# Deferring the tail of the gated-recurrence combine into the next half-block

## What was changed

Lines of the changed kernel are those of the file before plus 3 (from `trb` on) and other offsets from the combine on; the fences below show them. In passes 2 and 3:

- POOL's gated multiply no longer writes `a2b` in place; it writes a buffer of its own, `lrub[sm][h]`, in the 8 KB that the attention stage used for `r_a`.
- The square (ACT), the sum of squares (PE) and the scale (DVE) are put into a list, `cpend`, and appended by `cflush()` after the next half-block's `stage1` for both directions, ahead of its `stage2a`. `finish_tc` goes into the same list. What is left after the last half-block is flushed after the loop.

The number of instructions and their kinds stay the same; nothing moves in passes 0 and 1, and POOL's order doesn't change.

```diff
--- before.py
+++ after.py
@@ -671,6 +671,9 @@
             xcb = [[R_TMP.alloc([128, 512], BF16) for _ in range(2)] for _ in range(2)]
             lsq = [R_TMP.alloc([128, 512], BF16) for _ in range(2)]
             carry = R_TMP.alloc([128, 8], F32)
+            RA2 = Region(arena, R_OUTS.start + 2 * 16384, R_OUTS.start + 2 * 16384 + 8192)
+            lrub = [[RA2.alloc([128, 512], F32) for _ in range(2)] for _ in range(2)]
+            cpend = []
             trb = [RL.alloc([128, 512], F32) for _ in range(2)]
             rlt = [RL.alloc([128, 512], F32) for _ in range(2)]
             ab = [[RC.alloc([128, 512], F32) for _ in range(2)] for _ in range(2)]
@@ -773,29 +776,31 @@
                              reads=[dkey], writes=[kc])
                     if combine:
                         cur = a2b[sm][h]
+                        lb = lrub[sm][h]
+                        kl = "lrub%d%d" % (sm, h)
                         P.op("pool", lambda e, cc=cc, cur=cur: e.tensor_tensor(
                             out=cur, in0=cur, in1=yst[:, cc, t0:t0 + 512], op=ALU.add),
                             reads=[k2, ("yst", cc, tc)], writes=[k2])
-                        P.op("pool", lambda e, cc=cc, cur=cur: e.tensor_tensor(
-                            out=cur, in0=cur, in1=gg[:, cc, t0:t0 + 512], op=ALU.mult),
-                            reads=[k2, ("gg", cc, tc)], writes=[k2])
-                        P.op("act", lambda e, cur=cur: e.activation(out=lsq[sm], in_=cur, func=AF.Square),
-                             reads=[k2], writes=["lsq%d" % sm])
-                        NL, nlk = NLB[sm]
-                        P.op("pe", lambda e, cc=cc, NL=NL: e.matmul(NL, lhsT=ones_bf, rhs=lsq[sm],
-                                                                    start=(cc == 0), stop=(cc == 3)),
-                             reads=["cm", "lsq%d" % sm], writes=[nlk])
-
-                        def lru_scale(cc=cc, cur=cur, k2=k2):
+                        P.op("pool", lambda e, cc=cc, cur=cur, lb=lb: e.tensor_tensor(
+                            out=lb, in0=cur, in1=gg[:, cc, t0:t0 + 512], op=ALU.mult),
+                            reads=[k2, ("gg", cc, tc)], writes=[kl])
+
+                        def tail(cc=cc, lb=lb, kl=kl):
+                            NL, nlk = NLB[sm]
+                            P.op("act", lambda e: e.activation(out=lsq[sm], in_=lb, func=AF.Square),
+                                 reads=[kl], writes=["lsq%d" % sm])
+                            P.op("pe", lambda e: e.matmul(NL, lhsT=ones_bf, rhs=lsq[sm],
+                                                          start=(cc == 0), stop=(cc == 3)),
+                                 reads=["cm", "lsq%d" % sm], writes=[nlk])
                             P.op("dve", lambda e: e.tensor_scalar(
-                                out=lruT[:, cc, t0:t0 + 512], in0=cur, scalar1=col(PR, C_GLRU + cc),
+                                out=lruT[:, cc, t0:t0 + 512], in0=lb, scalar1=col(PR, C_GLRU + cc),
                                 scalar2=None, op0=ALU.mult),
-                                reads=[k2, "PR"], writes=[("lru", cc, tc)])
-                        if deferred:
-                            deferred.pop()()
-                        deferred.append(lru_scale)
-                while deferred:
-                    deferred.pop()()
+                                reads=[kl, "PR"], writes=[("lru", cc, tc)])
+                        cpend.append(tail)
+
+            def cflush():
+                while cpend:
+                    cpend.pop(0)()
 
             def finish_tc(sm, tc):
                 t0 = tc * 512
@@ -817,6 +822,7 @@
                     ccs = (2 * half, 2 * half + 1)
                     stage1(0, tcs[0], ccs)
                     stage1(1, tcs[1], ccs)
+                    cflush()
                     if p == 0 and half == 0:
                         conv_chunk(1)
                     if p == 0 and half == 1:
@@ -826,8 +832,9 @@
                     stage2b(0, tcs[0], ccs, p == 0, combine)
                     stage2b(1, tcs[1], ccs, p == 0, combine)
                 if combine:
-                    finish_tc(0, tcs[0])
-                    finish_tc(1, tcs[1])
+                    cpend.append(lambda t_=tcs[0]: finish_tc(0, t_))
+                    cpend.append(lambda t_=tcs[1]: finish_tc(1, t_))
+            cflush()
 
             P.barrier(col(scr, 3))
             warm()
```

## What the kernel has to compute

```
r = sigmoid(x @ w_r + b_r);  i = sigmoid(x @ w_i + b_i)
a = exp(-LRU_C * r * softplus(-lam))
h_t = a_t * h_(t-1) + sqrt(1 - a_t^2) * (i * x)_t        # once forward, once reversed
lru_out = (y_fwd + y_bwd) * gelu(gl)
mixed = concat([rms_norm(attn_out, g_attn), rms_norm(lru_out, g_lru)])
h = h + mixed @ w_out                                    # then a SwiGLU FFN with its own residual
```

## The kernel as it stood

| what | value |
|---|---|
| time before, median of 2 runs | 2653.64 us (2651.78 to 2655.49) |
| the profiled execution: its time | 2654.01 us |
| its span (slowest core, core 3) | 2652.5 us; the cores' spans are 2626.7 to 2652.5 |
| busy share of the span | PE 73%, DVE 49%, ACT 45%, POOL 18% |
| stage C, first sequence, passes 2 and 3 (652 to 776 us) | DVE busy 77.47, ACT 70.59, POOL 60.66, PE 20.41 of 124.00 us |
| stage C, second sequence, passes 2 and 3 (1963 to 2087 us) | DVE busy 77.84, ACT 69.93, POOL 60.67, PE 20.42 of 124.00 us |
| stage D, first half of the first sequence (776 to 1060 us) | PE busy 273.07 of 284.00 us |

### Its profile

How to read it: one execution, slowest core, us unless ns; L and a number is a source line. 1 busy time by engine, 2 the same in 40 slices (tenths; PEclk the granted TensorE clock), 3 DMA queues, 4 the chain that set the end, 5 groups by cost and what they waited for, 6 DMA issues and landing times.

```text
span 2652.5 us, 24505 instructions; the slowest of 8 cores (2626.7 to 2652.5 us)
## 1 busy us (share of the span) xinstructions
PE 1937.7 (73%) x8528; PEld 750.6 (28%) x8528; DVE 1299.6 (49%) x1654; ACT 1193.7 (45%) x1642; POOL 476.2 (18%) x443
## 2 busy tenths in 40 slices
PE   1878888521138999899948888884111599999998
PEld 0332222100013444344413322221000244443443
DVE  1554777796654431433116547667776543214431
ACT  1666888686632110211026678886676321002110
POOL 1211000013431221022111200000144212111221
PEclk7999999855569999999979989997555699999999
DMA  7110000001023889488871000000200258893887
GB/s 125 64 32 1 1 1 1 1 16 24 0 68 35 76 85 130 91 76 84 119 159 51 13 0 1 1 1 1 36 4 0 72 49 79 96 165 39 75 86 113
DMA packets 312823, 137.29 MB, mean 52 GB/s; under 512 B 279552, under 2 KB 285824, under 8 KB 312448
## 3 DMA queue, kind: packets, MB, share of 16 engines
q0 software_dynamic: 286416, 81.15, 31.0%
q1 hardware_dynamic: 26288, 54.57, 6.3%
HBM read 200.05 MB, written 16.78 MB: 82 GB/s over the span
## 4 chain that ended last, share of the span: by engine, by line
PE 53%; DVE 22%; ACT 10%; DMA 7%; POOL 4%; issue 4%; ACTq 0%; DVEq 0%; SPq 0%; POOLq 0%
PE ps_all L891 11%; PE ps_all L895 11%; PE ps_all L919 9%; DVE arena L587 4%; DVE arena L589 4%; PE ps_all L379 3%; PE ps_all L576 3%; PE ps_all L532 3%; DVE arena L692 3%; DMA arena<-w_down 2%; DMA arena<-xT 2%; PE ps_all L848 2%; PE ps_all L853 2%; POOL arena L779 2%; PE ps_all L579 2%
## 5 line engine op out<-in xcount | busy, mean ns | idle before, releaser
L537 ACT ACTIVATE arena<-ps_all 128x1024 bf16<-128x1024 f32 x512 | 478.1, 1045 | 82.1 <-PE ps_all L532 81.5
L891 PE MATMUL ps_all<-arena 128*128 128x512 bf16 x1408 | 338.9, 384 | 14.0 <-DVE arena L872 14.0
L900 ACT ACTIVATE arena<-ps_all 128x512 f32<-128x512 f32 x176 | 105.1, 597 | 509.2 <-PE ps_all L891 509.2
L895 PE MATMUL ps_all<-arena 128*128 128x512 bf16 x1408 | 333.0, 379 | 0.0
L919 PE MATMUL ps_all<-arena 128*128 128x512 bf16 x1408 | 307.6, 380 | 12.3 <-DMA arena<-w_down 12.1
L902 DVE SCALAR_TENSOR_TENSOR arena<-arena,ps_all 128x512 f32<-128x512 f32 x176 | 121.1, 688 | 300.7 <-ACT arena L900 300.7
L379 PE MATMUL ps_all<-arena 128*128 128x512 bf16 x832 | 199.6, 395 | 28.6 <-DVE arena L363 28.6
L576 PE MATMUL ps_all<-arena 128*65 128x512 bf16 x512 | 207.3, 405 | 10.5 <-DVE arena L583 10.0
L532 PE MATMUL ps_all<-arena 64*128 64x512 bf16 x1024 | 200.5, 387 | 2.5 <-ACT arena L537 2.0
L579 PE MATMUL ps_all<-arena 128*128 128x512 bf16 x512 | 195.0, 381 | 6.6 <-DVE arena L585 6.6
L710 PE MATMUL ps_all<-arena 128*128 128x512 bf16 x64 | 38.0, 593 | 218.4 <-ACT arena L701 218.4
(11 more groups left out here) (117 smaller groups left out, 2629.8 us busy)
## 6 DMA issues: line engine op xcount, KB each, us to landing
arena<-xT SPq DMA_DIRECT2D x16, 2048.0 KB, 11.5
arena<-w_gate POOLq DMA_DIRECT2D x88, 256.0 KB, 4.5
arena<-w_up POOLq DMA_DIRECT2D x88, 256.0 KB, 5.6
arena<-w_down POOLq DMA_DIRECT2D x32, 704.0 KB, 9.5
outT<-arena SPq DMA_DIRECT2D x64, 256.0 KB, 2.7
arena<-rope SPq DMA_DIRECT2D x2, 2048.0 KB, 11.0
arena<-w_in POOLq DMA_DIRECT2D x4, 1024.0 KB, 37.9
arena<-w_out POOLq DMA_DIRECT2D x4, 1024.0 KB, 9.3
```

What stands on the lines that cost most here:

```text
L537: P.op("act", lambda e: e.activation(out=pb, in_=S2[sl], func=AF.Exp, scale=0.125), reads=S2K[sl], writes=["Pb%d" % (si % 3)])
L891: P.op("pe", lambda e, G=G, k=k, sl=sl, c0=c0: e.matmul(G, lhsT=wgb[sl][:, k, :], rhs=u2T[:, k, c0:c0 + 512], start=(k == 0), stop=(k == 7 ...
L895: P.op("pe", lambda e, U=U, k=k, sl=sl, c0=c0: e.matmul(U, lhsT=wub[sl][:, k, :], rhs=u2T[:, k, c0:c0 + 512], start=(k == 0), stop=(k == 7 ...
```

## Timing with the edit

Run time went down by 1.6%.

The changed kernel takes 2613.57 us (median of 9 runs, 2608.38 to 2622.85) against 2656.08 us before (median of 8 runs): a ratio of 0.984, 95% interval 0.9823 to 0.9857. The forecast was 2614 us. In some executions, of before and of several versions, one half of the chip has a lower clock and takes some per cent longer; the times and ratios here leave these out.

The account below looks back on a forecast made before the run. A chain of waits across engines, mainly ACT's squares on POOL's multiply, sets the pace. Savings of 7.0 + 4.7 + 6.9 + 1.15 = 19.7 us per sequence, 39.4 for two, give 2614 us; forecast's range 2606 to 2622, 8-in-10 range 2601 to 2632.

Parts of the forecast that it names:

- The bound: Stage C, passes 2 and 3: no engine saturated; ACT's squares wait for POOL's gated multiply, 48.3 us in one sequence.
- The walk through a half-block: Combine to next half-block, passes 2 and 3: instruction by instruction with DVE and POOL taking turns, 32.4 to 25.4 us.
- The step that failed: who gets the port: Combine: POOL keeps its turn over instructions that needn't wait; second add directly follows the multiply, third L754 ends at 7.71.
- The sums: Passes 2 and 3: half-blocks save 7.0, 4.7 and 6.9 us, the end 1.15; 19.7 per sequence, 39.4 for two.
- The roots: First half-block of pass 3: eight multiplies L805 now in front of the scans, 30.3 us against 34.99.
- Without blocking: Rival, combine: DVE and POOL don't block each other; half-block 21.8 us, whole time 2580 us; chance 0.06.
- By turns without any overlap: Rival, combine: DVE and POOL alternate and their lengths add up; half-block 27.3 us, whole time 2628 us; chance 0.17.
- The moved work on the path with nothing regained: Rival: scales and L805 ahead of the scans, next stage1 no sooner; 9.7 us per sequence lost, 2673 us; chance 0.04.
- TensorE's clock: Rival: shorter pause ahead of stage D makes the clock grant smaller, 3.4% less giving back 39 us; chance 0.03.

Follow-up runs that it names:

- the version with early scales: Against the change: DVE's four scales right behind the scans of their own half-block, squares, sums and finish_tc still deferred; 2602.45 us, ratio to before 0.9799.

## Review

### Why the prediction was right, and where it was off

- **The bound.** That a chain and no engine set the pace, with ACT's squares as its link, is shown by the two halves of the change: with the squares deferred and the scales early it is 0.9799, with the scales deferred and the squares in place 0.9998. Taking away DVE's waits at its scales, which the prediction named beside it, was worth nothing by itself.
- **The walk through a half-block.** POOL's last combine multiply ends at t = 15.82 (forecast 16.2), ACT's squares begin at 14.98 (15.2) and the first Ln at 20.41 (20.5), the four L729 end at 20.44 (20.2), the scales start at 23.13 (23.8) and the next L757 at 24.71 (25.4). The steps on ACT hold to 0.2 us, and the squares behind `stage1` loaded no table. `tib` was free in time in this half-block only. In the next two the last Tanh had to wait 1.5 us for the fourth scan, which the walk had as free:

```profile
700.83 0.69 ACT L722 ACTIVATE arena<-ps_all,arena 128x512 f32<-128x512 f32 x1 [1.49 <-DVE arena L771]
```

  It cost nothing, since the squares still began at t = 13.7 in both.
- **The step that failed: who gets the port.** The third L754 was to wait for POOL's multiply and the add behind it, to t = 7.71. It ended at t = 6.50, ahead of the add:

```profile
667.70 1.96 POOL L784 TENSOR_TENSOR arena<-arena 128x512 f32<-128x512 f32 x1
...
668.80 1.39 DVE L757 TENSOR_TENSOR arena<-arena 128x512 f32<-128x512 f32 x1
...
669.61 1.71 POOL L781 TENSOR_TENSOR arena<-arena 128x512 f32<-128x512 f32 x1
```

  DVE got its turn between two instructions of POOL that don't depend on each other, and the first L732 did so between two L729 (1.25 us, not 3.2). The order of turns was wrong and the sum nearly right: it came out 0.7 us too long per half-block, 0.4 of it in the combine and the rest behind the four L729. That the two orders differ by so little was luck for the forecast; I had generalised from one place in the trace.
- **The sums.** 7.7, 5.4 and 7.6 us for the three half-blocks and 1.3 for the last, 22.0 per sequence, where 7.0, 4.7, 6.9 and 1.15 were forecast, 19.7. For both sequences 44.0 against 39.4; the medians differ by 42.5. That the forecast met the median to 0.4 us is partly chance: before had come out at 2653.6 in two runs and is 2656.1 in eight, which took off 2.4 of the 4.6, and the medians differ by 1.5 less than the half-blocks add up to.
- **The roots.** The eight multiplies are in front of the scans as predicted (29.56, forecast 30.3), and it was still right to move the whole list: with the roots, and so the squares ahead of them, left in place it was 33.56.
- **The rivals.** Without blocking, half-blocks of 21.8: no, L757 and the scans take 1.39 and 2.17 us beside POOL. By turns without any overlap, 27.3: no, 24.71. The moved work on the path with nothing regained: true of the scales alone, 1 us per half-block, as the version with early scales shows, and drowned by what the squares gave. TensorE's clock: stage D has 556.7 and 560.4 us before and 559.4 and 557.6 after, at a granted share of 0.986 and 0.984 before and 0.984 and 0.987 after (medians of the cores); the shorter stage C ahead of it can't be seen in either.
- **Missed.** The same chain had a place where the moved scales cost nothing, the 4.25 us of DVE behind the scans. The prediction had the wait (POOL's four multiplies start at 16.2, the scans end at 12.7) and didn't use it.

### What to carry to other kernels

When no engine is busy and the program's order is the queue, look at what an engine has queued behind its wait: the work to move is the waiting instruction on the engine whose next work is independent, here ACT's squares in front of `stage1`, and it needs a buffer of its own to be movable. Move only that, and place the rest where its engine waits anyway; deferring everything can put free work back onto the path, as the scales did here. DVE and POOL instructions that met here took nearly the sum of their times (1.67 us per pair that alone takes 0.75 and 1.0), so a walk can add them, whoever goes first.

### What the runs showed of the hardware

- DVE and POOL, both without a pause, took turns one by one, 1.67 us per pair of a 0.75 us DVE instruction and a 1.0 us POOL one. That fits the Trainium skill, "SBUF — State Buffer", section "Who interferes with whom", that the second one blocks for the whole instruction.
- A DVE scale that came behind the first of four due POOL multiplies waited for all four in pass 1 of both kernels and in two of the experiments (3.23 to 3.24 us, with and without a DMA issue ahead), and for one only in the combine of the change (1.25 us). What decides was not found.
- Four DMA issues of POOL for one region, each waiting for the last landing, stop POOL for 25 us, and through it DVE and ACT. One at a time behind `stage1` they gave back 16 us per sequence; stage D doesn't show them, and in stage C the first half-block of pass 1 is 0.9 us longer (15.73 to 16.67).
